# Splitting each weight block in 4 pieces instead of 16 on GpSimd

## What was changed

The number of pieces in which GpSimd computes the low part of a weight block goes from 16 to 4. Every block of 2048 columns is then done by 4 instructions of 512 columns each instead of 16 of 128; the shorter blocks are cut in 4 as well (400, 384 and 128 columns instead of 100, 96 and 32). The number that the semaphore `w_split` has to reach, and its size per layer, follow from the same constant.

```diff
@@ -39,7 +39,7 @@
 NEG = -1e30
 WBLK = 2048
 NSLOT = 4
-PIECES = 16
+PIECES = 4
 ZW = 4 * P + 2
 VO = 2 * P
 OG = VO + 2 * (HD + 1)
```

## What the kernel has to compute

```python
z = rmsnorm(x) @ w_in                       # 1024 -> 3600 columns
x = x + y @ w_out                           # behind windowed attention (8 heads) and mLSTM (8 heads)
gate, val = jnp.split(rmsnorm(x) @ w_up, 2, axis=-1)
y = jax.nn.gelu(conv(gate)) * val           # 2816 columns
x = x + y @ w_down
x = x + jax.nn.sigmoid(rmsnorm(x) @ w_gate) * (p @ w_proj)
```

## Where the time went without the edit

| | |
|---|---|
| time, median of 3 | 3283.83 us (3282.84 to 3285.26) |
| profiled execution: its time, its span | 3285.26 us, 3283.4 us |
| busy: TensorE, VectorE, ScalarE, GpSimd | 96%, 56%, 31%, 27% |
| chain that ended last: TensorE, VectorE, ScalarE, GpSimd | 87%, 8%, 2%, 1% |
| split on GpSimd (L821) | 1952 instructions, 862.4 us busy |
| VectorE's idle time before L2297, ended by TensorE | 262.3 us over 132 steps |
| granted TensorE clock, mean | 0.979 |

### One profiled run, no edit

The page is one execution under the profiler, slowest core; times in us unless marked ns, Lnnn a source line. Parts: engine busy times, 40 slices in busy tenths (PEclk is TensorE's granted clock), DMA queues, the critical chain, the costliest instruction groups (busy, mean ns, idle before and its releaser), DMA issues.

```text
span 3283.4 us, 51027 instructions
## 1 busy us (share of the span) xinstructions
PE 3156.8 (96%) x19573; PEld 2872.6 (87%) x19573; DVE 1853.7 (56%) x4392; ACT 1025.8 (31%) x2091; POOL 893.7 (27%) x2028
## 2 busy tenths in 40 slices
PE   7999999899999999999999999997999999999999
PEld 6787677489999999999987776774999999999998
DVE  5666545665555555557466754457555555555563
ACT  5334344533211111115334433444331111111251
POOL 3111122403332233323322220233052233323331
PEclk8999999899999999999999999997999999999999
DMA  5211223531111111110221111327111112111111
GB/s 163 56 49 46 57 68 76 185 81 52 65 39 52 39 39 65 40 52 20 93 61 53 46 46 47 81 75 235 40 52 52 39 39 65 39 52 40 39 36 70
DMA packets 209690, 208.87 MB, mean 64 GB/s; under 512 B 36484, under 2 KB 182852, under 8 KB 207344
## 3 DMA queue, kind: packets, MB, share of 16 engines
q1 hardware_dynamic: 209448, 205.62, 21.0%
HBM read 173.96 MB, written 31.61 MB: 63 GB/s over the span
## 4 chain that ended last, share of the span: by engine, by line
PE 87%; DVE 8%; ACT 2%; issue 1%; POOL 1%; DMA 0%; SPq 0%; DVEq 0%; ACTq 0%
PE ps L862 25%; PE ps L864 25%; PE ps L863 25%; PE ps L1007 2%; PE ps L978 2%; PE ps L993 2%; PE ps L1139 1%; POOL wlo L821 1%; PE ps L1122 1%; PE ps L1200 1%; DVE acc L1780 1%; DVE lo L1785 1%; PE ps L1203 1%; DVE att L1920 0%; PE ps L952 0%
## 5 line engine op out<-in xcount | busy, mean ns | idle before, releaser
L821 POOL TENSOR_TENSOR wlo<-raw,whi 128x128 fp32r<-128x128 f32 (+3 forms) x1952 | 862.4, 481 | 1904.8 <-ACT whi L1383 1446.7
L862 PE MATMUL ps<-hi,wlo 128*128 128x344 f32 x2880 | 929.9, 323 | 13.5 <-POOL wlo L821 8.1
L864 PE MATMUL ps<-hi,whi 128*128 128x344 f32 x2880 | 924.3, 321 | 0.0
L863 PE MATMUL ps<-lo,whi 128*128 128x344 f32 x2880 | 923.6, 321 | 0.0
L862 PEld LDWEIGHTS ps<-hi,wlo 128*128 128x128 f32 x2880 | 546.1, 190 | 16.2 <-POOL wlo L821 8.6
L864 PEld LDWEIGHTS ps<-hi,whi 128*128 128x128 f32 x2880 | 545.2, 189 | 0.0
L863 PEld LDWEIGHTS ps<-lo,whi 128*128 128x128 f32 x2880 | 544.4, 189 | 0.6
L862 PE MATMUL ps<-whi,lo 128*128 128x512 f32 (+5 forms) x1152 | 449.6, 390 | 2.5 <-issue 1.4
L864 PE MATMUL ps<-whi,hi 128*128 128x512 f32 (+5 forms) x1152 | 424.7, 369 | 0.0
L863 PE MATMUL ps<-wlo,hi 128*128 128x512 f32 (+5 forms) x1152 | 423.0, 367 | 0.0
L2318 DVE TENSOR_TENSOR X<-X,ps 128x344 f32<-128x344 f32 x528 | 268.2, 512 | 184.6 <-PE ps L864 182.8
(11 more groups left out here) (294 smaller groups left out, 3802.3 us busy)
## 6 DMA issues: line engine op xcount, KB each, us to landing
raw<-in_w_up SPq DMA_DIRECT2D x44, 1024.0 KB, 5.1
raw<-in_w_in SPq DMA_DIRECT2D x112, 256.0 KB, 4.5
raw<-in_w_down SPq DMA_DIRECT2D x22, 1024.0 KB, 5.0
kvb<-in_cache_win_k SPq DMA_DIRECT2D x48, 256.0 KB, 3.3
x_scratch<-X SPq DMA_DIRECT2D x8, 1032.0 KB, 5.1
X<-x_scratch SPq DMA_DIRECT2D x4, 2064.0 KB, 12.6
raw<-in_w_out SPq DMA_DIRECT2D x8, 1024.0 KB, 9.1
raw<-in_w_ple_gate SPq DMA_DIRECT2D x8, 1024.0 KB, 5.1
```

Of the source, the lines that this page charges most:

```text
L821: pool.tensor_tensor(out=wlo[:, s, r], in0=raw[:, s, r], in1=whi[:, s, r].bitcast(F32), op=ALU.subtract).then_inc(w_split, 1)
L862: nc.tensor.matmul(out, a_lo, b_hi, start=first, stop=False)
L863: nc.tensor.matmul(out, a_hi, b_lo, start=False, stop=False)
L864: return nc.tensor.matmul(out, a_hi, b_hi, start=False, stop=last)
```

## On the chip

The edit cost 0.51% of the run time.

| | before | after |
|---|---|---|
| time, median | 3283.34 us (4 runs, 3278.54 to 3285.26) | 3300.23 us (4 runs, 3295.69 to 3300.97) |
| ratio of the times, 95% interval | | 1.0051, 1.0037 to 1.0064 |
| span of the profiled execution | 3283.4 us | 3298.6 us |
| busy: TensorE, VectorE, GpSimd | 3156.8, 1853.7, 893.7 us | 3160.2, 1942.3, 631.2 us |
| chain that ended last: TensorE, VectorE, GpSimd | 87%, 8%, 1% | 84%, 11%, 0% |

The kernel became slower by half a per cent. GpSimd is busy for 262 us less, VectorE for 89 us more, with the same number of instructions on every engine but GpSimd.

What follows compares the result with a forecast made beforehand. TensorE was taken to bound the kernel. Two waits with the slow matmuls behind them, 2 x (3.3 + 2) = 10.6 us, come off and 2 us are charged for VectorE: 3275 us, from 3264 to 3290.

Steps and rivals of the forecast that it cites:

- The cost of a piece: GpSimd's split: 512 columns take 1.27 us, four pieces 5.1 us for 8.0, or 6.3 for 9.45 under VectorE's load.
- The gain at the two waits: Start of each layer's feed-forward part: TensorE's wait shrinks 3.3 us, slow matmuls behind it save 2 us; 10.6 us together.
- The charge for VectorE: VectorE instructions held by a GpSimd piece under way, in attention and feed-forward: 2 us charged in all.
- slack for the holds: Feed-forward part: VectorE has slack for holds of 0.7 us or more by a 1.3 us piece.
- a single event of 0.7 us or more: A 1.3 us GpSimd piece may hold a VectorE instruction by 0.7 us or more, where holds reached 0.27 us before.
- The rival named in the prediction: Attention: one piece in five of 32 blocks' four adds 0.8 us, 20 us lost, 3293 us; chance of slower 0.20.

## Looking back

### Why the prediction was wrong

**The main cause.** The kernel got slower, 3300.2 us for 3283.3, because GpSimd's pieces, the instructions in which it computes a block's low part, now last 0.98 to 1.3 us and hold small VectorE instructions, those that normalise queries and keys (L1833 to L1836). In VectorE's order these stand ahead of the maximum of the scores (L1922), for which TensorE waits. With four pieces only in the 16 blocks that are split during attention the kernel took 3299.3 us against 3281.7; with the full change, but three times a layer a split held back until VectorE's normalisation was done, it took 3278.2 us. In the full change attention grew by 19.1 us over the two layers. The small instructions took 14.1 us more there, and TensorE's wait for the maximum grew from 6.8 to 20.5 us. Behind one such wait the granted clock was 0.66 for 5 us where it had been 1.00; over attention as a whole it was 0.98 for 1.00, and TensorE was busy for 10.5 us more.

**The cost of a piece: right.** The forecast was 1.27 us for 512 columns, and 6.3 us instead of 9.45 for a split of four such pieces while VectorE is loaded. Measured were 1.357 us in the mean of all, 1.25 us in a run of eight back to back, and 5.93 us for the split. The estimate came from two widths of the kernel before (0.24 us plus 2.0 ns a column). The Trainium skill, on its page "GPSIMD Engine Reference", section "Elementwise — side-by-side cycle accounting", has about 2.6 cycles per element for two inputs, an estimate of 2.2 ns at 1.2 GHz. The trace agrees: pieces of 384 and 512 columns took 0.98 and 1.25 us where they followed each other fastest, a difference of 2.1 ns a column.

**The gain at the two waits: right where it stands alone.** TensorE waits for a split once a layer, at the start of the feed-forward part, 8.1 us in all before the change. The forecast was that each wait shrinks by 3.3 us and that 2 us of slow matmuls behind each go too, 10.6 us together. With four pieces in just the first gate and value block of the feed-forward part the kernel took 3271.1 us for 3281.7, 10.6 us less. The waits fell to 1.2 us, which is 6.9 us, and in the first layer the granted clock between 775 and 785 us was 1.00 for 0.80. Both terms are of the forecast size; that the sum agrees to the tenth is luck.

**The charge for VectorE: wrong, and this term decided the sign.** The prediction saw from the longest durations of a copy and a tensor-scalar that pieces hold VectorE, and charged 2 us for all of it. Attention alone cost 19.1 us. The prediction also said that the feed-forward part has slack for the holds. There the full change is 2.2 us longer than before, where long pieces in the first gate and value block alone made it 10.6 us shorter, so 12.8 us of cost lie in that stage too. They lie at its two ends. In the long middle the slack did absorb them: the convolution's lines L2298 and L2305 took 44.8 us more there, and TensorE lost nothing. In the first group and the last ones it did not: TensorE's waits for the residual sums (L2318) grew from 0.7 to 8.6 us, with a lower clock behind one of them (0.69 in 832.5 to 838 us). Ahead of the first group VectorE computes low parts of its own, and the pieces of the block behind the first value block hold them: they took 9.05 us where that block was cut in four, with all others outside attention, and 6.56 where it was left in sixteen. What holds the last groups was not tried.

**Why the term came out too small.** It took a hold as a single event of 0.7 us or more, and had in mind the short tensor-scalar between the scores and the exponentials. That one, L1922, was never held: its longest is 157 ns before and after. In fact holds come in series: four small instructions ahead of it that depend on each other met four pieces, one each, and took 3.17 us for 1.05. That could be read before the change: in the same place they took 0.16, 0.26, 0.32 and 0.31 us, where the same four take 0.16 to 0.17 us wherever no split is under way (at 85.9, 100.8 and 134.8 us). That they take up to twice as long beside pieces that begin every 0.35 us pointed to a multiple beside longer ones.

**The rival named in the prediction: right in place, its size by luck.** It had attention's chain lose 20 us, a time of 3293 us, from one piece in five of 32 blocks that adds 0.8 us each. Attention did lose 19.1 us, but the splits it meets are those of 16 blocks, the instructions held were others than the one meant, and the loss came from six series of four holds and the lower clock behind the waits. The rival was given too little weight, and it kept the full gain of 11 us beside the loss, of which the feed-forward part left nothing.

### What to carry to other kernels

In this kernel a GpSimd piece that reads SBUF held a VectorE instruction with only SBUF operands for up to about its own length (0.17 us became 0.94 beside pieces of 0.98 us and 1.2 beside pieces of 1.3 us), and a series of small dependent ones paid that once for each piece it met. Choose the cut by block: long pieces where the split itself ends last and VectorE has room (10.6 us gained here), short pieces, or a later start, where TensorE waits for VectorE (17.6 us lost here with long ones, and won back by the later start). Before lengthening, look in the timeline for small VectorE instructions next to GpSimd's work that already take longer than their like.

### What the runs showed of the hardware

GpSimd and VectorE did not share evenly during a split. Three of the four 12-column instructions on VectorE, 0.17 us each on their own, lasted 0.92 to 0.94 us beside pieces of 0.98 us (the first met the end of a piece and lasted 0.38), while VectorE's instructions that read PSUM kept their length within 0.3 us in sum. Fewer pieces also meant fewer holds in places: the two-column copy L2295 had a mean of 221 ns before and 162 ns after, and its longest was 169 ns for 425: no piece met it any more. So the effect of a longer piece on a given line can have either sign, and only the lines on the chain decide.
